# Seven products of FFN1 in a form with four-part sums, and down-weight sums made by accumulating transfers

**Profiler page.** How to read it: one execution, slowest core, us unless ns; L and a number is a source line. 1 busy time by engine, 2 the same in 40 slices (tenths; PEclk the granted TensorE clock), 3 DMA queues, 4 the chain that set the end, 5 groups by cost and what they waited for, 6 DMA issues and landing times.

```text
span 977.8 us, 15980 instructions; the slowest of 8 cores (956.8 to 977.8 us)
## 1 busy us (share of the span) xinstructions
PE 911.6 (93%) x6599; PEld 857.4 (88%) x6599; DVE 676.7 (69%) x783; ACT 408.2 (42%) x584; POOL 373.2 (38%) x230
## 2 busy tenths in 40 slices
PE   1778999998899999999998999999999999989997
PEld 1667999998899999999998999999999987568886
DVE  4998958786586878877569646554674947369763
ACT  4453423332323244233426433333422555566662
POOL 2985736767574685833220000000302510045331
PEclk9799999999999999999999999999999999978887
DMA  8004175464548456241658855555535545669960
GB/s 256 14 1 127 62 224 179 155 197 128 174 124 281 142 190 212 102 163 61 239 147 281 264 167 175 180 195 189 170 100 175 148 173 194 215 218 323 340 237 22
DMA packets 50440, 169.79 MB, mean 174 GB/s; under 512 B 6936, under 2 KB 8512, under 8 KB 40000
## 3 DMA queue, kind: packets, MB, share of 16 engines
q1 hardware_dynamic: 50336, 168.76, 52.9%
q0 software_dynamic: 32, 0.01, 0.0%
HBM read 133.30 MB, written 35.46 MB: 173 GB/s over the span
## 4 chain that ended last, share of the span: by engine, by line
PE 66%; DVE 16%; DMA 7%; issue 3%; ACT 2%; POOL 1%; SPq 1%; DVEq 0%; POOLq 0%; ACTq 0%
PE ps L760 20%; PE ps L761 20%; PE ps L762 20%; DVE w_lo L1577 5%; DMA wd_dram<-wd_raw 4%; DVE c L1588 2%; DVE x_lo L1570 2%; PE ps L1070 1%; DMA d_in<-wd_dram 1%; DVE n_f L1705 1%; POOL w_sum L1968 1%; DVE h L1622 1%; DVE n_lo L1692 1%; DMA a_in<-act_dram 1%; PE ps L1085 1%
## 5 line engine op out<-in xcount | busy, mean ns | idle before, releaser
L760 PE MATMUL ps<-x_hi,w_hi 128*128 128x260 f32 x1232 | 358.0, 291 | 32.7 <-DVE w_lo L1577 22.5
L761 PE MATMUL ps<-x_lo,w_hi 128*128 128x260 f32 x1232 | 351.7, 285 | 0.0
L762 PE MATMUL ps<-x_hi,w_lo 128*128 128x260 f32 x1232 | 350.7, 285 | 0.0
L760 PEld LDWEIGHTS ps<-x_hi,w_hi 128*128 128x128 f32 x1232 | 235.3, 191 | 42.1 <-DVE w_lo L1577 27.8
L762 PEld LDWEIGHTS ps<-x_hi,w_lo 128*128 128x128 f32 x1232 | 236.2, 192 | 0.0
L761 PEld LDWEIGHTS ps<-x_lo,w_hi 128*128 128x128 f32 x1232 | 235.5, 191 | 0.1
L1968 POOL TENSOR_TENSOR w_sum<-w_raw 128x512 f32<-128x512 f32 x110 | 173.4, 1587 | 103.9 <-DVE w_lo L1577 66.8
L760 PE MATMUL ps<-a_hi,d_hi 128*128 128x260 f32 x616 | 175.3, 285 | 2.5 <-DVE h L1622 1.3
L762 PE MATMUL ps<-a_hi,d_lo 128*128 128x260 f32 x616 | 174.5, 283 | 0.0
L761 PE MATMUL ps<-a_lo,d_hi 128*128 128x260 f32 x616 | 174.4, 283 | 0.0
L1577 DVE TENSOR_TENSOR w_lo<-w_sum,w_hi 128x512 fp32r<-128x512 f32 x110 | 113.7, 1035 | 64.1 <-ACT w_hi L1203 64.1
(11 more groups left out here) (222 smaller groups left out, 1303.2 us busy)
## 6 DMA issues: line engine op xcount, KB each, us to landing
raw<-in_w_slabs_dram SPq DMA_DIRECT2D x33, 1024.0 KB, 11.0
a_in<-act_dram SPq DMA_DIRECT2D x35, 520.0 KB, 4.8
d_in<-wd_dram SPq DMA_DIRECT2D x25, 512.0 KB, 3.9
act_dram<-act_sums SPq DMA_DIRECT2D x11, 1040.0 KB, 5.1
wd_raw<-in_w_down_dram SPq DMA_DIRECT2D x11, 1024.0 KB, 9.6
wd_dram<-wd_sum SPq DMA_DIRECT2D x22, 512.0 KB, 6.9
w_raw<-in_w_gate_dram SPq DMA_DIRECT2D x10, 1024.0 KB, 6.1
w_raw<-in_w_up_dram SPq DMA_DIRECT2D x10, 1024.0 KB, 6.7
```

Of the source, the lines that this page charges most:

```text
L760: pe.matmul(o, wh, xh, start=first, stop=False)
L761: pe.matmul(o, wh, xl, start=False, stop=False)
L762: return pe.matmul(o, wl, xh, start=False, stop=last)
```

**Old kernel.**

| what | value |
|---|---|
| times, two runs | 973.95 and 1033.92 us |
| the profiled execution's own time | 979.6 us |
| its span (slowest core, core 2) | 977.8 us |
| spans of the eight cores | 956.8 to 977.8 us |
| TensorE busy | 911.6 us (93%) |
| VectorE busy | 676.7 us (69%) |
| ScalarE busy | 408.2 us (42%) |
| GpSimd busy | 373.2 us (38%) |
| moved by DMA | 169.79 MB |

**Task.**

```python
def swiglu(x, wg, wu, wd):
    return (jax.nn.silu(x @ wg) * (x @ wu)) @ wd
# D_MODEL = 1024, D_FF = 2816, 16 meta tokens and 1024 real ones
for layer in range(1):
    h = h + 0.5 * swiglu(rmsnorm(h, g_ffn1[layer]), w1_gate[layer], w1_up[layer], w1_down[layer])
    n = rmsnorm(h, g_mix[layer])
    proj = n @ w_in[layer]
    ...
    h = h + jnp.concatenate([out_a, out_b], axis=-1) @ w_o[layer]
    h = h + 0.5 * swiglu(rmsnorm(h, g_ffn2[layer]), w2_gate[layer], w2_up[layer], w2_down[layer])
return rmsnorm(h, g_final)[:, N_META:]
```

**Modification.** The seven products use another form: sums of four, built in a chain (sum 6 from sum 5, sum 3 from sum 6), four weight sums instead of five per set; one output block takes the first product by a copy, and every further product enters by one or two adds (seven adds and one copy, before eight adds and four copies). The stores and sums of the down weights in phase 1 are gone. In phase 2 the first block is loaded as before, and up to three more are added by transfers that GpSimd issues, each after the one before it has landed. The drain targets per product change, the order of the rounds too, and the squares of half the rows of h are taken during the last round.

```diff
-DOWN = (4, 2, 5, 7, 1, 6, 3)
+DOWN = (1, 6, 7, 4, 2, 5, 3)
+D_PARTS = {1: ((0, 0),), 2: ((0, 1),), 4: ((1, 1),), 5: ((1, 0), (1, 1)), 7: ((1, 0), (0, 0)),
+           6: ((1, 0), (1, 1), (0, 0)), 3: ((1, 0), (1, 1), (0, 0), (0, 1))}
+DOWN_TARGETS = {1: (((0, 0), 0.5), ((0, 1), 0.5), ((1, 0), -0.5), ((1, 1), -0.5)), 2: (((0, 0), 0.5),),
+                6: (((0, 1), -0.5), ((1, 0), 0.5), ((1, 1), 0.5)), 7: (((1, 0), -0.5), ((1, 1), -0.5)),
+                5: (((0, 1), -0.5), ((1, 1), 0.5)), 3: (((0, 1), 0.5),), 4: (((1, 0), 0.5),)}
...
+W_PLAIN = {1: (0, 0), 2: (0, 1), 4: (1, 1)}
+W_SUMS = {5: ((1, 0), (1, 1), ALU.add), 6: (5, (0, 0), ALU.subtract), 3: ((0, 1), 6, ALU.subtract),
+          7: ((0, 0), (1, 0), ALU.subtract)}
+C_ADDS = {2: (((0, 0), (1, 0)),), 6: (((0, 1), (1, 0)),), 7: (((1, 0), (0, 1)),),
+          5: (((1, 1), (1, 0)), ((0, 1), (0, 1))), 3: (((0, 1), (0, 1)),), 4: (((1, 0), (1, 0)),)}
...
-                j, x = divmod(s - 20, WD_EVERY)
-                if 0 <= j < GROUPS and x in (0, 1, 3, 4, 5):
-                    wd_sums(j, (0, 1, 3, 4, 5).index(x))
+            def down_sum(n, x):
+
+                parts = D_PARTS[down_unit(n)[0]]
+                if x + 1 < len(parts):
+                    if x == 0:
+                        pool.wait_ge(s_d_in[n % ND], D_IN0 + 16 * (n // ND + 1))
+                    else:
+                        pool.wait_ge(s_d_acc[n % ND], d_accs(n) - 16 * (len(parts) - 1 - x))
+                    pool.dma_start(d_in[n % ND][:, 0:len(down_unit(n)[1]), :], d_part(n, parts[x + 1]),
+                                   accum_op=ALU.add).then_inc(s_d_acc[n % ND], 16)
...
-            for k in range(1, DC):
-                square_add(k)
+            for n in range(UNITS + 2):
+                if n == UNITS - NU + 3:
+                    for k in range(1, DC):
+                        square_add(k)
+                for x in (2, 1, 0):
+                    if 0 <= n - x < UNITS:
+                        down_sum(n - x, x)
...
+                if n == UNITS - NU + 2:
+                    for k in range(1, KH):
+                        square_add(k)
```

More of the change, by code:

```diff
@@ L61 @@
 KH = DC // 2
[L62 to L75, removed]
+PRODUCTS = (1, 2, 6, 7, 5, 3, 4)
+HEAD = (1, 2, 5, 6, 3, 7, 4)
+W_PLAIN = {1: (0, 0), 2: (0, 1), 4: (1, 1)}
+W_SUMS = {5: ((1, 0), (1, 1), ALU.add), 6: (5, (0, 0), ALU.subtract), 3: ((0, 1), 6, ALU.subtract),
+          7: ((0, 0), (1, 0), ALU.subtract)}
+SUM_ORDER = (5, 6, 7, 3)
+X_PLAIN = {1: (0, 0), 2: (1, 0), 3: (1, 1)}
+X_SUMS = (5, 6, 7, 4)
+TARGETS = {1: ((1, 0), (0, 0), (0, 1), (1, 1)), 2: ((0, 0),), 6: ((1, 0), (0, 1), (1, 1)), 7: ((1, 0), (1, 1)),
+           5: ((0, 1), (1, 1)), 3: ((0, 1),), 4: ((1, 0),)}
+C_ADDS = {2: (((0, 0), (1, 0)),), 6: (((0, 1), (1, 0)),), 7: (((1, 0), (0, 1)),),
+          5: (((1, 1), (1, 0)), ((0, 1), (0, 1))), 3: (((0, 1), (0, 1)),), 4: (((1, 0), (1, 0)),)}
+HEAD_ADDS = {**{m: tuple((c, c) for c in TARGETS[m]) for m in (6, 7, 3, 4)},
+             2: C_ADDS[2], 5: (((0, 1), (1, 0)), ((1, 1), (1, 0)))}
+STEPS = [(0, _x, _m) for _m in HEAD for _x in range(2)]
 for _g in range(1, GROUPS - 1):
@@ L81, with c_adds_of @@
 LAST_OF = {_s[:2]: _i for _i, _s in enumerate(STEPS)}
+STEP_OF = {_s: _i for _i, _s in enumerate(STEPS)}
 LAST = len(STEPS) - 2 * len(PRODUCTS)
+def c_adds_of(s):
+    g, x, m = STEPS[s]
+    return (C_ADDS if g else HEAD_ADDS).get(m, ())
 def counts_by_step():
-    total = dict.fromkeys(("sums", "copies", "adds"), 0)
+    total = dict.fromkeys(("copies", "adds"), 0)
     counts = {k: [] for k in total}
@@ L90, in counts_by_step @@
     for s, (g, x, m) in enumerate(STEPS):
-        total["sums"] += len(W_PARTS[m]) > 1
-        for c, _ in COPIES.get(m, ()):
+        if m == 1:
             total["copies"] += 1
-            written[g, x, c] = ("copy", total["copies"])
-        for c, _ in ADDS.get(m, ()):
+            written[g, x, (1, 0)] = ("copy", total["copies"])
+        for dst, src in c_adds_of(s):
             total["adds"] += 1
-            needs[s, c] = written[g, x, c]
-            written[g, x, c] = ("add", total["adds"])
+            needs[s, dst] = written[g, x, src]
+            written[g, x, dst] = ("add", total["adds"])
         for k in total:
@@ L244, in hybrid_layer @@
         x_lo = {m: sb(f"x{m}_lo", [P, KH, HT], F32R, at=x_at[m] + x_bytes) for m in PRODUCTS}
-        b_at = {(0, 0): x_at[6], (1, 1): x_at[3] + x_bytes, (1, 0): x_at[7], (0, 1): x_at[3]}
+        b_at = {(0, 0): x_at[7], (0, 1): x_at[7] + x_bytes, (1, 0): x_at[4] + x_bytes, (1, 1): x_at[3] + x_bytes}
         b = {kj: sb(f"b{kj[0]}{kj[1]}", [P, KH, HT], at=a) for kj, a in b_at.items()}
-        x_sum = {m: sb(f"x{m}_sum", [P, KH, HT], at=x_at[m] + x_bytes) for m in X_SUMS}
+        x_sum_at = {5: x_at[3], 6: x_at[7], 7: x_at[7] + x_bytes, 4: x_at[4] + x_bytes}
+        x_sum = {m: sb(f"x{m}_sum", [P, KH, HT], at=x_sum_at[m]) for m in X_SUMS}
         c_at = n_at + 14 * x_bytes
@@ L268, in hybrid_layer @@
         sum_at = [after_raw + 4 * D + 2 * D * k for k in range(3)]
-        sum_at += [x_at[1] + a for a in (x_bytes, x_bytes + 2 * D, 0, 2 * D, 4 * D, 6 * D)]
+        sum_at += [x_at[4] + 2 * D * k for k in range(3)]
+        sum_at += [h_at + 16 * T + 2 * D * k for k in range(3)]
         w_sum = [sb(f"w_sum{k}", [P, KH, P], at=a) for k, a in enumerate(sum_at)]
[L272 to L276, removed]
+        d_at = [x_at[1], x_at[1] + x_bytes, c_places[2], after_raw, raw_at[1], raw_at[0]]
         ND = len(d_at)
@@ L280, in hybrid_layer @@
         d_in = [sb(f"d_in{k}", [P, 2, D // 2], at=a + 4 * D) for k, a in enumerate(d_at)]
-        a_at = [[x_at[4], x_at[4] + x_bytes, x_at[5], x_at[5] + x_bytes, x_at[7], x_at[7] + x_bytes // 2],
-                [x_at[1], x_at[1] + x_bytes, x_at[6], x_at[6] + x_bytes, x_at[3], x_at[3] + x_bytes]]
+        a_at = [[x_at[m] + k * x_bytes for m in PRODUCTS[1:4] for k in range(2)],
+                [x_at[m] + k * x_bytes for m in PRODUCTS[4:7] for k in range(2)]]
+        for places in a_at:
+            places[5] = places[4] + x_bytes // 2
         a_hi = [[sb(f"a_hi{k}{u}", [P, len(p), HT], F32R, at=a_at[k][u]) for u, p in enumerate(PAIRS)] for k in range(2)]
@@ L456, in hybrid_layer @@
         s_gate2, s_prod2, s_at_mm, s_at_hi, s_at_lo = (sem(f"s_{x}") for x in ("gate2", "prod2", "at_mm", "at_hi", "at_lo"))
-        s_h3, s_h3_sq, s_h3_sum, s_h3_std, s_h3_g, s_h3_rstd = (sem(f"s_{x}") for x in (
-            "h3", "h3_sq", "h3_sum", "h3_std", "h3_g", "h3_rstd"))
+        s_h3_sq, s_h3_sum = sem("s_h3_sq"), sem("s_h3_sum")
+        s_h3, s_h3_g, H3_0 = s_h2, s_h2_g, 2
+        s_h3_std, s_h3_rstd, H3_STD0 = s_h2_std, s_h2_rstd, 1
         s_y = sems("s_y", 2)
@@ L464, in hybrid_layer @@
         n_pieces = len(PIECES)
-        SUM_STEPS = [s for s, x in enumerate(STEPS) if len(W_PARTS[x[2]]) > 1]
+        SUMS = [(0, x, m) for m in SUM_ORDER for x in range(2)]
+        for g, x, m in STEPS[2 * len(PRODUCTS):]:
+            SUMS += [(g, x, n) for n in {6: (5, 6), 7: (7,), 5: (3,)}.get(m, ())]
+        SUM_AT = {key: n for n, key in enumerate(SUMS)}
         DOWN_DONE = 4 * len(DOWN)
@@ L472, in wait_raw @@
             eng.wait_ge(s_raw[k % 2], 16 * (k // 2 + 1))
-            if g == 0 and m not in (2, 4):
+            if g == 0 and m not in (1, 2):
                 eng.wait_ge(s_first[x], 16)
         def wait_stored(eng, g):
-            eng.wait_ge(s_stored[g % 2], 48 * (g // 2 + 1))
+            eng.wait_ge(s_stored[g % 2], 32 * (g // 2 + 1))
         def down_unit(n):
@@ L490, in wait_unit, with d_accs, d_part, sum_place @@
                 eng.wait_ge(s_down, 4 * (r + 1))
-        RAW2_0 = [D_IN0 + 16 * len(range(k, UNITS, ND)) for k in range(ND)]
-        RAW2_0 += [D_IN0 + 16 * len(range(k, GROUPS, 2)) for k in range(2)]
-        down_bank = (6, 2, 4, 0)
[L496 to L505, removed]
+        def d_accs(n):
+            return 16 * sum(len(D_PARTS[down_unit(i)[0]]) - 1 for i in range(n % ND, n + 1, ND))
+        def d_part(n, part):
+            gs, (i, k) = down_unit(n)[1], part
+            return t["w1_down"][gs[0]:gs[-1] + 1, :, k, i * 512:(i + 1) * 512].rearrange("g p d -> p g d")
+        RAW2_0 = [D_IN0 + 16 * len(range(k, UNITS, ND)) for k in range(ND)] + [16] * (len(s_x) - ND)
+        down_bank = (6, 2, 4, 0)
+        PLACE_OF = {5: 0, 6: 1, 3: 1, 7: 2}
+        def sum_place(g, x, m):
+            k = LOADS.index((g, x))
+            if k in (1, len(LOADS) - 1):
+                return w_sum[(3 if k == 1 else 6) + PLACE_OF[m]]
+            return w_sum[PLACE_OF[m]]
+        def w_part(g, x, part):
+            i, k = part
+            return w_raw[LOADS.index((g, x)) % 2][:, i, k * KH:(k + 1) * KH, :]
+        def w_f32(s):
+            g, x, m = STEPS[s]
+            return w_part(g, x, W_PLAIN[m]) if m in W_PLAIN else sum_place(g, x, m)[:]
         def c_block(g, x, c):
@@ L534, in normed_low_waits, with square_place @@
```

(156 more changed lines are left out.)

93 lines of the change are left out of this document (34 added, 59 removed).

**Estimate beforehand.** The prediction took TensorE to bound both halves of FFN1. A gain of 20 us against a cost of 40 us put net 20 us on top of the lowest 974: 995 us, range 966 to 1016.

**After the run.** Run time went up by 11.0%.

The changed kernel is slower: 1.110 times the time of the kernel before (95% interval 1.104 to 1.116). Its runs took 1074.8 to 1086.7 us (four, median 1079.2), those of the kernel before 971.0 to 975.9 us (seven, median 973.95). The forecast was 995 us with a range of 966 to 1016, so its direction holds and its size doesn't: the measured time lies outside the range.

The account below looks back on a forecast made before the run.

Parts of the forecast that it names:

- Gain in phase 1: FFN1 phase 1: removing down-weight sums and stores saves 16 of TensorE's 17.9 us waiting for low weight halves.
- Gain at the end: End of FFN1: three of seven square sums move ahead and the last drain halves, about 4 us on the chain.
- Longer drains: Phase 2: first drain grows from 8 to 16 operations, second from 4 to 12; TensorE sees some 5 us.
- The latency of an addition: Phase 2 round changes: each accumulating transfer behind the load delays the drain by its whole latency, estimated at 5 us.
- The step that failed: Phase 2 round changes: no slack before drains, so the entered rounds' seven additions cost 35 us.
- The squares that "roughly cancel": GpSimd's squares ahead of the last sums roughly cancel against work that TensorE already waits behind; no net cost.
- the other side: Phase 2 sums early enough at about 2 us each: cost 18 us, 967 us total; faster by over 2% 0.15.

**Why the direction was right and the size wrong.**

**The main cause.** The down-weight sums, which before were made in phase 1 on an engine with idle time, became 42 accumulating transfers in phase 2 that TensorE has to wait for. With these transfers and their waits left out, the changed kernel took 957.3 us instead of 1079.2: they cost some 122 us, and everything else in the change gained 17 us on the kernel before (ratio 0.983, 0.977 to 0.989). On core 0, TensorE's waits in phase 2 were 106.1 us with them and 11.6 without. The Trainium skill, "DMA: Bandwidth & Descriptors", section "Rules for kernel authors", says why they must form a chain: an accumulating transfer reads its destination and writes it later, and another write in between is lost, so the next must wait for its semaphore. The kernel does so; no run here tried it without the wait.

**Gain in phase 1: about right, in part by luck.** The forecast was 16 us, from the waits for low halves of weights. On core 0 these waits fell from 10.9 us to nothing between 80 and 500 us; the 17.9 us that the forecast started from came from another core, whose clock was lower, and from a longer stretch. Without the additions, phase 2 began 18.1 us earlier on core 0 (at 494.2 us, 512.3 before); some 5.6 us of that were TensorE's busy time (461.0 to 455.4 us), which the forecast didn't name. Taking only the down-weight sums out of the kernel before gave 10 us in all. So the stores of these sums were the right thing to look at.

**Gain at the end: missed.** The forecast took 4 us from fewer square sums and a shorter last drain, as if they all lay in TensorE's way. In the kernel before, TensorE waited only 1.1 us behind that chain on core 0. It had other matmuls to do meanwhile: from the last matmul of FFN1 to the first one of the query weights it took 11.3 us before and 11.6 without the additions.

**Longer drains: right in size, but not the whole price of the new order.** The forecast was 5 us; TensorE's waits for drains without the additions were 7.2 us, 2.5 before. But phase 2 without the additions took 244.4 us on core 0, and 231.6 before. The rest of the difference is in the wait for the late block of hidden values (unit 5 of the first round, 4.4 us against 1.6) and in TensorE's busy time (231.8 us against 226.5, at a mean clock of 0.97 against 1.00).

**The latency of an addition: mis-sized.** The forecast charged seven additions at the round changes with 5 us each, 35 us. A landing took 8.9 us on the slowest core's page, 8.1 on core 0, and up to 13.4 us at the start of phase 2, where DMA engines were full. Seven at 8.1 us would still be only 57. The Trainium skill, "DMA: Bandwidth & Descriptors", section "Anatomy of one DMA — SWDGE (gpsimd) path", fits 2.0 us plus the bytes at 436 GB/s, an estimate of 3.2 us for 512 KB; the traces here, beside other loads, don't agree: 6.7 us for plain transfers from GpSimd, 8.9 for adding ones. Cutting each to a quarter of its bytes left 5.1 us and 1025.5 us of time; making them plain ones gave 1045.1 us. So bytes (72 us, if the cost is linear in them) and the adding itself (34 us) both count, and some 50 us aren't explained by bytes. These shares come from different single edits and overlap; they don't add up to 122.

**The step that failed: additions counted as one delay per round change, not as the pace of a chain.** The forecast saw that a drain stands in VectorE's program behind the split of unit n+4, and charged one chain of landings at each change of round: 10 us for the round with two additions per unit, 5 for each of the two rounds with one, 15 for the last one with three, nothing for the rest. On core 0 the places were right and the sizes weren't:

| round entered, additions per unit | forecast, us | TensorE's waits, us |
|---|---|---|
| second, two | 10 | 15.2, and 27.0 before it, at the late hidden block |
| third, one | 5 | 11.8 |
| fourth and fifth, none | 0 | 0.2 |
| sixth, one | 5 | 11.2 |
| seventh, three | 15 | 40.7 |

GpSimd issues a unit's second addition only after its first has landed. In the second round its steps came 8 to 14 us apart, and in the last one VectorE's splits came 9.5 to 9.7 us apart, while TensorE's matmuls of a unit take 5.8 us. VectorE splits four units of such a round before it drains the round ahead, so each wait holds several steps of the chain and not one landing.

Two runs bear on how much of it is order. With the splits three units ahead instead of five, and the early squares of the last round two units later, the kernel took 1035.7 us: that was worth 43 us. But 36.1 us of waits then appeared on the weights' low halves themselves, and 78 of the 122 us stayed. With only the late block of hidden values split earlier, its wait fell from 27.0 to 7.8 us, the longest drain wait rose from 14.5 to 33.4, and the time didn't fall (1078.5 us): what a trace books on one wait may be the chain behind it.

**The squares that "roughly cancel": they didn't.** The forecast set GpSimd's square sums against work that TensorE already waited behind. In the changed kernel they stand in GpSimd's program behind additions of later units, and on core 0 ScalarE stood 26.6 us for the first of them, with the splits of the next units behind it; the longest such wait was 1.4 us in the kernel before. The 40.7 us of the last row above follow this stall. With the splits and the early squares moved, the wait ahead of the last round was 3.3 us, but ScalarE's stall was still 29.8 us, and a wait of 17.4 us for low halves stood behind it. What putting the square sums ahead of the additions would give wasn't tried.

**The clock.** Waits cost a little more than themselves. TensorE's granted clock was 0.50 (1.2 GHz) in the stretch of 530 to 549 us, after 10 us in which it had done nothing, and 0.87 in 573 to 583 us. Its busy time on core 0 was 910.9 us, against 892.7 without the additions, for the same 6599 matmuls.

**The sums of the forecast.** Two slips change nothing in it: 974 and 20 make 994, not 995, and for the other side seven additions of 2 us with the 5 us of drains make 19, not 18.

What stays open: how the remaining 78 us divide between the chain of additions within a unit, the square sums in GpSimd's program, the six slots, which let a load start only five units ahead, and the bytes. More slots, or additions of more units in flight at once, weren't tried.

**What to carry to other kernels.**

When sums move from an idle engine into transfers, compare the pace of the transfers (landing time for each step in flight) with the time the consumer takes for a unit, before counting latencies at the joints: where each step had to wait for the one before, it came every 8 to 14 us, against 5.8 us of matmuls. Look up which idle time the old place used: the sums in phase 1 cost 10 us in all, their replacement 122. And a wait that the trace names is worth its length only if nothing behind it waits for the same event; here some 19 of 27 us could be moved, but not saved. Last, look at what else stands in the program of the engine that issues the transfers: sums of squares that took 1.3 us each held another engine for 26.6 us, because they stood behind additions.

**What the runs showed of the hardware.**

- Adding made a transfer from GpSimd dearer at each point that the profile shows: 1289 against 692 ns to issue, 10560 against 5632 packets for 20.2 MB, 8.9 against 6.7 us to land for 512 KB.
- A transfer of 128 KB through that queue, added, still took 5.1 us to land, about as long as a plain one of 512 KB from SyncE beside it (5.2 us).
- The plain loads beside the additions slowed too: 5.7 us, against 4.9 without the additions. In the kernel before, loads of the same size took 5.0 us straight from the weights and 3.9 us from the DRAM buffer of sums.
- After 10 us without work TensorE's granted clock was 0.50 in the next 19 us, and 0.66 in the 4 us of full work behind them.
- VectorE's subtraction that makes the low half of a weight sum (128 by 512) took a mean of 1035 ns in the kernel before, 813 with only GpSimd's down-weight sums taken out, and 730 in the changed kernel, where GpSimd sums less still; its shortest ones took about 675 ns in the kernel before too.
